# Eight-core hybrid trunk layer: own rows of x copied by ScalarE, constants spread on chip from six columns

### Which function is being tuned?

```
h    = rms(x) * g1;  P = h @ W_in                    # q, k, v of A and B, three parts of C
A    = softmax(q k' * scale + clipped relative bias, chunk mask) v          # 16 heads
B    = (softmax(q1 k1' + mask) - lam * softmax(q2 k2' + mask)) v, rms per head * b_subln_g
C    = Bg * causal_conv3(Cg * xin)
x1   = x + (gA*A + gB*B + gC*C) @ W_o                # gates: sigmoid(h @ W_gate + b_gate)
out  = x1 + relu(rms(x1) * g2 @ W1)^2 @ W2
```

### What was edited?

ScalarE writes `x_own` with two Copy activations (64 x 1024 each) at the end of its work on the last keys, and the transfers inside SBUF go. The constants are no longer loaded, except the sub-norm gain, which gets a transfer of its own. The `first` block has six more columns, four for the mask (one for each chunk of 64 keys) and two for the selection rows, and GpSimd spreads them by two broadcast copies, sets the ones and adds two halves of the identity for the pair sum. Those that read constants wait for GpSimd's semaphore.

```diff
--- before.py
+++ after.py
@@ -134,7 +134,7 @@
         gA = sb("gA", [P, HALF])
         gB = sb("gB", [P, HALF])
         first = sb("first", t["first"].shape)
-        consts = sb("consts", t["consts"].shape)
+        consts = sb("consts", [P, P + 2 * CHUNK + WINDOW + 2 * HD])
         kq_gain = sb("kq_gain", [P, 2])
         neg_half = sb("neg_half", [P, NB * MH])
         lam_p, lam_e = sb("lam_p", [P, 2]), sb("lam_e", [P, 2])
@@ -154,8 +154,8 @@
             ends = np.cumsum(widths)
             return [array[:, end - width:end] for width, end in zip(widths, ends)]
 
-        ident, gains_norm, gains, pick, lam_cols, tap_cols, far_bias = columns(
-            first, [P, 2 * KT, 4, 2, 4, 3 * KT, MH])
+        ident, gains_norm, gains, pick, lam_cols, tap_cols, far_bias, mask_cols, half_cols = columns(
+            first, [P, 2 * KT, 4, 2, 4, 3 * KT, MH, NB * 2, 2])
         tap = tap_cols.rearrange("p (j m h) -> p j m h", j=3, h=2)
         norm_g = gains_norm.rearrange("p (i k) -> p i k", i=2)
         half_rows, pair_sum, ones, mask, sub_g = columns(consts, [P, CHUNK, CHUNK, WINDOW, 2 * HD])
@@ -203,8 +203,8 @@
         raw_full = [sem(f"raw_full{i}") for i in range(RING)]
         last_full = sem("last_full")
         x_in = [sem(f"x_in{b}") for b in range(NB)]
-        first_in, consts_in = sem("first_in"), sem("consts_in")
-        gateb_in, x_own_in, rel_in = sem("gateb_in"), sem("x_own_in"), sem("rel_in")
+        first_in, sub_g_in = sem("first_in"), sem("sub_g_in")
+        gateb_in, rel_in = sem("gateb_in"), sem("rel_in")
         stored = sem("stored")
 
         own_done, win_done = sem("own_done"), sem("win_done")
@@ -216,7 +216,7 @@
         side_read = [sem(f"side_read{i}") for i in range(2)]
 
         x_hi, h_split_hi, h_split_lo, p_hi = sem("x_hi"), sem("h_split_hi"), sem("h_split_lo"), sem("p_hi")
-        half_set = sem("half_set")
+        half_set, consts_set, x_own_set = sem("half_set"), sem("consts_set"), sem("x_own_set")
         ssx_done, msx_done, rx_done = (sem(n) for n in ("ssx_done", "msx_done", "rx_done"))
         prep_done, lam_prod, lam_exp, lam_diff = (
             sem(n) for n in ("prep_done", "lam_prod", "lam_exp", "lam_diff"))
@@ -233,7 +233,7 @@
         mix_part, mix_done = sem("mix_part"), sem("mix_done")
         x1_done, ss1_done, r1_done, mine_done = (sem(n) for n in ("x1_done", "ss1_done", "r1_done", "mine_done"))
         hid_done, result_done = sem("hid_done"), sem("result_done")
-        CONV_STEPS = 5
+        CONV_STEPS, CONSTS = 5, 4
 
 
         def units(name, n, first=0):
@@ -319,13 +319,6 @@
                     sp.dma_start(row_pair(bias_rows, g),
                                  t["b_gate"][0, g * D:(g + 1) * D].rearrange("(h n) -> h n", h=2)) \
                         .then_inc(gateb_in, 16)
-
-            def copy_own_x():
-                sp.wait_ge(*full_of("bias_c", 1))
-                sp.wait_ge(x_in[NB - 1], 16)
-                for h in range(2):
-                    sp.dma_start(x_own[h * CHUNK:(h + 1) * CHUNK, :], x[CHUNK:P, NB - 1, h * HALF:(h + 1) * HALF]) \
-                        .then_inc(x_own_in, 16)
 
             def load_rel():
 
@@ -349,11 +342,9 @@
                     sp.wait_ge(*arrived(*LOADS[n - AHEAD + 1]))
                     sp.dma_start(slot[:, HALF:D], rows[:, HALF:D]).then_inc(last_full, 16)
                 if at == ("own", 0, 3):
-                    sp.dma_start(consts[:, :], t["consts"]).then_inc(consts_in, 16)
+                    sp.dma_start(sub_g, t["sub_g"]).then_inc(sub_g_in, 16)
                 elif at == ("own", 0, 9):
                     load_gate_biases()
-                elif at == ("solo", "g_c", 0):
-                    copy_own_x()
                 elif at == ("own", 1, 9):
                     load_rel()
             for c in range(2):
@@ -427,7 +418,7 @@
             def own_rows():
 
                 pe.wait_ge(*before("rx", 0))
-                pe.wait_ge(consts_in, 16)
+                pe.wait_ge(consts_set, CONSTS)
                 pe.wait_ge(lam_prod, 1)
                 pe.wait_ge(rx_done, 1)
                 o = bank_of("rx", 0)
@@ -854,6 +845,14 @@
                 act.wait_ge(*full_of("bias_" + g, c))
                 nc.scalar.activation(dst[:, c * N:(c + 1) * N], bank_of("bias_" + g, c), ACT.Copy) \
                     .then_inc(read_of("bias_" + g, c)[0], 1)
+
+            def own_x():
+
+                act.wait_ge(x_in[NB - 1], 16)
+                act.wait_ge(*full_of("bias_c", 1))
+                for h in range(2):
+                    nc.scalar.activation(x_own[h * CHUNK:(h + 1) * CHUNK, :],
+                                         x[CHUNK:P, NB - 1, h * HALF:(h + 1) * HALF], ACT.Copy).then_inc(x_own_set, 1)
 
             def gate(name, dst):
                 if name == "g_c":
@@ -934,10 +933,11 @@
             normalise_keys(KEYS_A1)
             for i in range(4):
                 keys_out(KEYS_A1, i)
+            own_x()
 
             gate("g_a", gA)
             exponentials("a")
-            act.wait_ge(x_own_in, 32)
+            act.wait_ge(x_own_set, 2)
             for k in range(0, KT, 2):
                 mixed_out("y_b", k)
 
@@ -1059,6 +1059,8 @@
                 name = "scores_" + br
                 if i == 0:
                     dve.wait_ge(rq_done, "ba".index(br) + 1)
+                    if br == "b":
+                        dve.wait_ge(consts_set, CONSTS)
                     if br == "a":
                         dve.wait_ge(rel_ready, 2)
                 dve.wait_ge(*full_of(name, i))
@@ -1167,7 +1169,7 @@
 
             def prepare():
 
-                dve.wait_ge(consts_in, 16)
+                dve.wait_ge(sub_g_in, 16)
                 for i in range(2):
                     nc.vector.scalar_tensor_tensor(out=kq_gain[:, i:i + 1], in0=gains[:, 2 * i:2 * i + 1],
                                                    scalar=SCALE, in1=gains[:, 2 * i + 1:2 * i + 2], op0=MUL,
@@ -1242,7 +1244,7 @@
             x_conv_out()
 
             row_reciprocals("a")
-            dve.wait_ge(x_own_in, 32)
+            dve.wait_ge(x_own_set, 2)
             for k in range(1, KT, 2):
                 mixed_out("y_b", k)
             gate_sum("g_c", gC, acc_of["g_c"], stream_done("g_c"), solo_read)
@@ -1305,6 +1307,16 @@
                 pool.wait_ge(wait, count)
                 nc.gpsimd.tensor_tensor(dst[:, :], src[:, :], neg_half[:, 0:n], ALU.pow).then_inc(done, 1)
 
+            def set_constants():
+
+                pool.wait_ge(first_in, 16)
+                nc.gpsimd.memset(ones, 1.0).then_inc(consts_set, 1)
+                nc.gpsimd.tensor_tensor(pair_sum, ident[:, 0:CHUNK], ident[:, CHUNK:P], ADD).then_inc(consts_set, 1)
+                for array, cols in ((mask, mask_cols), (half_rows, half_cols)):
+                    n = cols.shape[1]
+                    nc.gpsimd.tensor_copy(array.rearrange("p (n c) -> p n c", n=n),
+                                          cols.unsqueeze(2).to_broadcast([P, n, CHUNK])).then_inc(consts_set, 1)
+
             def convolve():
 
                 for i in (2, 3):
@@ -1324,6 +1336,7 @@
                     pool.wait_ge(conv, 2 * back)
                     nc.gpsimd.tensor_tensor(convT, convT, termT, ADD).then_inc(conv, 1)
 
+            set_constants()
             rsqrt(r_x, ms_x, NB, msx_done, 1, rx_done)
             for branch_no in range(2):
                 rsqrt(r_k, ms_k, NB * MH, msk_done, 2 * branch_no + 1, rk_done)
@@ -1331,7 +1344,7 @@
                 rsqrt(r_k, ms_k, NB * MH, msk_done, 2 * branch_no + 2, rk_done)
                 if branch_no == 0:
                     pool.wait_ge(rel_in, 16)
-                    pool.wait_ge(consts_in, 16)
+                    pool.wait_ge(consts_set, CONSTS)
                     nc.gpsimd.tensor_tensor(rel_near, rel_near,
                                             mask[:, CHUNK:WINDOW].unsqueeze(1).to_broadcast([P, MH, NEAR]), ADD) \
                         .then_inc(rel_ready, 1)
@@ -1351,22 +1364,14 @@
     return near.reshape(2, rel.shape[0] // 2, CHUNK, WINDOW - CHUNK).transpose(0, 2, 1, 3).reshape(P, -1)
 
 
-def first_columns(norm_gains, gains, lam, taps, far_bias, part):
+def first_columns(norm_gains, gains, lam, taps, far_bias, part, chunk):
 
     pick = np.repeat(np.eye(2, dtype=np.float32)[part:part + 1], P, 0)
-    return np.concatenate([np.eye(P, dtype=np.float32), norm_gains, gains, pick, lam, taps, far_bias], 1)
-
-
-def constants(mask, sub_g):
-
-
-    i = np.arange(P)
-    half_rows = np.zeros((P, P))
-    for row in range(0, P, ROW_STEP):
-        half_rows[row, :CHUNK] = half_rows[row + 1, CHUNK:] = 1
-    pair_sum = i[:, None] % CHUNK == np.arange(CHUNK)[None, :]
-    parts = [half_rows, pair_sum, np.ones((P, CHUNK))]
-    return np.concatenate([p.astype(np.float32) for p in parts] + [np.repeat(v, P, 0) for v in (mask, sub_g)], 1)
+
+    absent = np.arange(0, WINDOW, CHUNK) + (chunk + 1) * CHUNK < WINDOW
```

(9 more changed lines are left out.)

### What did one profiled run look like?

How to read it: one execution, slowest core, us unless ns; L and a number is a source line. 1 busy time by engine, 2 the same in 40 slices (tenths; PEclk the granted TensorE clock), 3 DMA queues, 4 the chain that set the end, 5 groups by cost and what they waited for, 6 DMA issues and landing times.

```text
span 971.9 us, 11906 instructions; the slowest of 8 cores (967.8 to 971.9 us)
## 1 busy us (share of the span) xinstructions
PE 856.2 (88%) x4556; PEld 435.9 (45%) x4556; DVE 157.8 (16%) x217; ACT 199.2 (20%) x444; POOL 32.4 (3%) x21
## 2 busy tenths in 40 slices
PE   3999999999999999999998999978777787666666
PEld 1656566334655665234565458462222242241144
DVE  2242322103323222122111122011000000000000
ACT  2242733413416433412121011000000000000000
POOL 0000100300000100100040000000000000000000
PEclk9999999999999999999999999998888888999999
DMA  8999999999999999999999999999999999999996
GB/s 269 340 333 338 340 338 345 331 343 341 333 342 339 337 339 341 323 322 342 336 344 331 343 341 339 335 335 341 344 336 340 338 337 344 341 338 335 338 340 217
DMA packets 45154, 323.74 MB, mean 333 GB/s; under 512 B 5030, under 2 KB 5414, under 8 KB 6060
## 3 DMA queue, kind: packets, MB, share of 16 engines
q1 hardware_dynamic: 45100, 322.99, 98.2%
HBM read 322.18 MB, written 0.26 MB: 332 GB/s over the span
## 4 chain that ended last, share of the span: by engine, by line
DMA 59%; PE 39%; ACT 1%; issue 1%; SPq 0%; DVE 0%; ACTq 0%; DVEq 0%
DMA raw<-weights_dram 59%; PE acc_own L371 15%; PE acc_win L405 5%; PE acc_win L406 5%; PE acc_win L407 4%; PE acc_win L394 3%; PE acc_win L371 3%; PE side L418 1%; PE side L493 1%; PE side L467 1%; PE side L494 1%; PE side L495 1%; PE side L520 1%; ACT keys L802 0%; PE acc_win L381 0%
## 5 line engine op out<-in xcount | busy, mean ns | idle before, releaser
L371 PE MATMUL acc_own<-raw,own_h 128*64 128x512 f32 x896 | 210.3, 606 | 5.2 <-DMA raw<-weights_dram 3.1
L371 PEld LDWEIGHTS acc_own<-raw,own_h 128*64 128x64 f32 x896 | 60.3, 138 | 121.0 <-issue 119.7
L991 DVE TENSOR_TENSOR w_lo<-raw,w_hi 128x1024 fp32r<-128x1024 f32 x64 | 78.0, 1225 | 208.3 <-ACT w_hi L732 208.3
L732 ACT ACTIVATE w_hi<-raw 128x1024 fp32r<-128x1024 f32 x64 | 67.1, 1056 | 178.8 <-PE acc_win L407 126.3
L405 PE MATMUL acc_win<-w_hi,hT_hi 128*128 128x512 f32 x256 | 103.4, 404 | 0.0
L406 PE MATMUL acc_win<-w_hi,hT_lo 128*128 128x512 f32 x256 | 100.0, 390 | 0.0
L407 PE MATMUL acc_win<-w_lo,hT_hi 128*128 128x512 f32 x256 | 99.9, 390 | 0.0
L371 PE MATMUL acc_own<-raw,kT 128*64 128x512 f32 x256 | 69.8, 668 | 29.2 <-DMA raw<-weights_dram 29.2
L371 PE MATMUL acc_win<-raw,kT 128*64 128x512 f32 x256 | 71.0, 680 | 25.2 <-DMA raw<-weights_dram 24.7
L381 PE MATMUL acc_win<-raw,kT 128*64 128x256 f32 x496 | 64.1, 399 | 26.1 <-DMA raw<-weights_dram 26.1
L371 PE MATMUL acc_win<-raw,own_h 128*64 128x512 f32 x256 | 62.1, 627 | 4.5 <-DMA raw<-weights_dram 2.6
(11 more groups left out here) (140 smaller groups left out, 550.3 us busy)
## 6 DMA issues: line engine op xcount, KB each, us to landing
raw<-weights_dram SPq DMA_DIRECT2D x303, 1024.0 KB, 15.5
x<-xw_dram SPq DMA_DIRECT2D x2, 1024.0 KB, 8.8
raw<-weights_dram SPq DMA_DIRECT2D x2, 512.0 KB, 11.3
wide<-rel_near_dram SPq DMA_DIRECT2D x1, 768.0 KB, 17.1
wide<-x SPq DMA_DIRECT2D x2, 256.0 KB, 11.1
consts<-consts_dram SPq DMA_DIRECT2D x1, 384.0 KB, 16.0
out_dram<-kT SPq DMA_DIRECT2D x2, 128.0 KB, 1.8
first<-first_dram SPq DMA_DIRECT2D x1, 113.0 KB, 2.7
```

Source lines behind the costliest of these rows:

```text
L371: done = nc.tensor.matmul(acc[h * CHUNK:(h + 1) * CHUNK, c * N:(c + 1) * N], stationary, moving[:, (h * 2 + c) * N:(h * 2 + c + 1) * N], s ...
L732: nc.scalar.activation(w_hi[:, n % SPLIT, :], raw[:, slot_of("keys", i, k // 2), (k % 2) * HALF:(k % 2 + 1) * HALF], ACT.Copy).then_inc(sp ...
L991: nc.vector.tensor_tensor(w_lo[:, n % SPLIT, :], raw[:, slot_of("keys", i, k // 2), (k % 2) * HALF:(k % 2 + 1) * HALF], w_hi[:, n % SPLIT, ...
```

### How long did it take before?

| | |
|---|---|
| median of the runs | 974.07 us |
| profiled execution, own time | 973.95 us |
| its span, slowest core | 971.9 us (cores 967.8 to 971.9) |
| PE / ACT / DVE / POOL busy | 856.2 / 199.2 / 157.8 / 32.4 us |
| moved by the DMA engines | 323.74 MB, mean 333 GB/s |
| chain that ended last | DMA 59%, PE 39%, ACT 1%: DMA to 96 us and from 486 us, nearly all PE from 98 to 484 us |

### What was predicted before the run?

Transfers were taken to bound the kernel nearly everywhere; 0.8 + 1.5 + 0.8 = 3.1 us, cut to 2.5 us for possible slot waits, off some 973.7 us gave 971.2 us, range 969.0 to 973.8 us.

### What happened to the run time?

Run time stayed within half a per cent, down by 0.24%.

| | before | after |
|---|---|---|
| median of the runs | 973.90 us | 971.59 us |
| ratio of the times | | 0.9976, 95% interval 0.9968 to 0.9985 |
| span of the profiled execution, slowest core | 971.9 us | 970.4 us |
| moved by the DMA engines, slowest core | 323.74 MB | 322.95 MB |
| ScalarE busy, GpSimd busy | 199.2, 32.4 us | 201.3, 33.4 us |

What follows compares the result with a forecast made beforehand.

Steps and rivals of the forecast that it cites:

- That the queue bounds the kernel even where the chain names TensorE: From 98 to 484 us: DMA share 0.96 and 1.00 in the long stretches, so what the queue must move counts most.
- That the new work is hidden: ScalarE's two copies, 2.1 us from 415.5 us, precede a 20.5 us wait; GpSimd's four small operations fit before 70 us.
- 0.8 us for the constants and 1.5 us for the copies by their bytes: At 339 GB/s, 256 KB fewer constants early save 0.8 us; two 256 KB copies of x leaving the queue save 1.5 us.
- 0.8 us on top, because the copy seemed dearer than its bytes: From 412 to 418 us, 245 GB/s instead of 339 suggested 1.7 us lost behind the copy's issue; half was counted.
- The discount of 0.6 us for gains lost in TensorE's stretch: Where TensorE paces, part of the copy's gain may become longer slot waits: 2.5 us taken instead of 3.1 us.
- A lower granted clock as the way to more time: From 98 to 484 us TensorE limits, the gain is lost and earlier weights lower its clock a little: 975.5 us.

### Why the prediction came out right, and where one of its terms was wrong

The main cause: the change takes 0.79 MB off a queue whose 16 DMA engines are busy almost without a break (from 98 to 484 us a share of 0.99 to 1.00 at 336 to 338 GB/s on all eight cores before), and the kernel ends when that queue has moved its 323 MB. 0.79 MB at 0.339 MB per us are 2.3 us, and the kernel became 2.3 us faster, 0.9976 of its time, interval 0.9968 to 0.9985; a second measurement gave 0.9977. Changed alone, the copy by ScalarE gave 1.7 us (0.9983, interval 0.9973 to 0.9992), and the constants 0.3 us (0.9997, 0.9984 to 1.0011), or 0.7 us by the mean span of the eight cores. The copy is the part that is shown to pay; for the constants the sign is likely and no more.

1. *That the queue bounds the kernel even where the chain names TensorE: right.* The page before put 39% of the span on TensorE, nearly all of 98 to 484 us, and the copy was issued at 411 us, inside it. With the removal of the copy alone the end came 1.7 us earlier. Eight pairs of spare copies, 2.1 MB written to places that nothing reads, cost the same in that stretch as in one where TensorE waits for weights (mean spans of 967.2 and 967.1 us over the cores below 980 us, 964.8 us for the kernel before; measured once). Had TensorE been the limit, the first would have been nearly free. TensorE does pace its own work there: with the constants changed in both, it reached the end of its stretch at 488.6 us with the copy on the queue and without it (mean of eight cores, one execution each), and only behind that was it ahead without the copy, by 0.8 us at 571 us and by 2.4 us at 670 us. The ring of ten slots carries a gain or a loss of the queue over TensorE's stretch: the waits for a slot grew from 82 to 99 us in the mean of the cores, but the longest was 9.0 us while a tile is under way for 15.5 us, and the engines' share stayed at 0.99 to 1.00.

2. *That the new work is hidden: right.* ScalarE's two copies took 2.13 us, as forecast (2.1 us), and its next wait shrank from 20.48 to 18.32 us. GpSimd was done at 4.5 us and had nothing to do until 69.8 us.

3. *0.8 us for the constants and 1.5 us for the copies by their bytes: right within the errors,* 0.3 to 0.7 us and 1.7 us.

4. *0.8 us on top, because the copy seemed dearer than its bytes: wrong.* It was read from 6 us of one core, 412 to 418 us, at 245 GB/s. That was the lowest rate of the eight cores in these 6 us (245 to 321 GB/s, mean 283), and the bytes that were missing landed just behind. The two stretches after the copy's issue on core 5 of the kernel before, with GB/s in the last column:

```profile
412.00:424.00 12.00, 12.00 (x72) 3.52 (x71) 0.00 (x0) 3.71 (x4) 0.00 (x0) 1.00 0.99 265
424.00:436.00 12.00, 12.00 (x84) 4.84 (x80) 4.41 (x16) 0.00 (x0) 0.00 (x0) 1.00 1.02 360
```

   The same of the kernel after, core 5:

```profile
412.00:424.00 12.00, 12.00 (x80) 3.89 (x78) 1.13 (x4) 4.57 (x5) 0.00 (x0) 1.00 0.96 335
424.00:436.00 12.00, 12.00 (x80) 3.88 (x78) 6.63 (x14) 1.03 (x1) 0.00 (x0) 1.00 1.01 322
```

   With the copies there is a dip and then a peak. Over all eight cores the 24 us moved (289 + 355) x 12 = 7.7 MB with the copies and (330 + 330) x 12 = 7.9 MB without: a surplus of at most 0.2 MB or 0.6 us, not 1.7 us; with the next 12 us added, both have moved 11.8 MB, and no surplus is left. The spare copies went further: 2.1 MB cost 5.0 us (1.0029 of before, against 0.9977 for the change without them, an error of some 1.5 us), or 4.2 us by the mean span of the cores (standard error 0.3). That is 2.4 or 2.0 us per MB, where the queue's rate makes 2.9. These copies were no dearer than their bytes, and by the mean span cheaper. For the change's own copy, 1.7 us for 0.52 MB, the interval is too wide to tell it from its bytes.

5. *The discount of 0.6 us for gains lost in TensorE's stretch: not needed,* as no such loss was seen. The surplus of 0.8 us that did not exist and this discount nearly cancelled, so it was in part luck that 971.2 us came so near to 971.59 us. The plain sum of bytes, 2.3 us, was the better forecast.

6. *A lower granted clock as the way to more time: not seen.* From 384 to 412 us three of the eight cores before and two of the eight after have a granted clock of 0.94, the others 1.00. In the profiled execution after, core 4 took 966.3 us at a mean clock of 0.966 and core 3 took 966.9 us at 0.995.

Of the spare transfers those from HBM were the dear ones. The same 2.1 MB read from HBM into the same columns cost 8.8 us over the kernel before (ratio 1.0090, interval 1.0074 to 1.0106) and 11 us over the changed one, over twice the copies' 5.0 us; by the mean span of the cores 8.8 us over the changed one against 4.2 us. The rate between 700 and 840 us tells it: 341 GB/s on core 3 without spare transfers, 347 with the copies inside SBUF, 333 with the reads from HBM, at a DMA share of 1.00 to 1.01 each. So a share of 1.00 does not say that the engines could move no more. That part of their time goes into waiting for HBM, and that a copy inside SBUF uses some of it, would explain the three rates, but nothing beyond them shows it.

The Trainium skill, "DMA: Bandwidth & Descriptors", in "Where 436 GB/s comes from", says that the HBM side binds transfers between HBM and SBUF, at about 358 GB/s for each core of a pair, and the fabric those inside SBUF, at 435. By that rule the copies inside SBUF would be the cheaper bytes. The traces agree with the order: from 700 to 840 us all eight cores of the changed kernel stream at 338 to 341 GB/s, and it is the copies inside SBUF that lift the rate, to 351 GB/s at most over these 140 us, which is under both ceilings.

### What carries over to other kernels?

Where the DMA engines are busy all the time and a deep ring lies between them and the engine that uses the data, count bytes: what leaves the queue comes off the end at the queue's rate, whatever the chain of waits names in that stretch. Waits for slots cost nothing here, the longest being 9.0 us where a tile is under way for 15.5 us and the DMA share staying at 0.99 to 1.00. Do not price a transfer by the dip in the rate behind its issue without adding the peak that follows, and not from one core; nor compare the chain of one core before with that of another after. Of 2.1 MB in small pieces the reads from HBM cost twice the copies inside SBUF. In the change itself that order was not seen: the copies gave 1.7 us for 0.52 MB, the constants 0.3 to 0.7 us for 0.26 MB, with errors too wide to rank them. Copies inside SBUF are worth taking off a full queue too, where an idle engine can do them.

### What was not expected?

- The same 2.1 MB in pieces of 2 KB per row cost 5.0 us as copies inside SBUF and 11 us as reads from HBM. By the rate of the weight tiles, 0.339 MB per us, they would cost 6.2 us. By the mean span of the cores they are 4.2 and 8.8 us. Why these reads cost 1.4 to 1.8 times the price of a weight tile's bytes (smaller pieces, rows 8 KB apart, half of the partitions) was not tried.
- The chain gave TensorE 18 to 49% on the eight cores of the kernel before and 20 to 50% on those of the kernel after, with spans within 0.6%. Between two resources that run level its shares are nearly arbitrary.
